# Re-ordering the beginning of a two-layer hybrid diffusion step

**Trace summary.** How to read it: one execution, slowest core, us unless ns; L and a number is a source line. 1 busy time by engine, 2 the same in 40 slices (tenths; PEclk the granted TensorE clock), 3 DMA queues, 4 the chain that set the end, 5 groups by cost and what they waited for, 6 DMA issues and landing times.

```text
span 1985.3 us, 41063 instructions
## 1 busy us (share of the span) xinstructions
PE 1824.0 (92%) x16663; PEld 1644.4 (83%) x16663; DVE 1101.7 (55%) x1617; ACT 884.8 (45%) x1322; POOL 506.3 (26%) x385
## 2 busy tenths in 40 slices
PE   4998879899999999989979889999799999999996
PEld 3996868787899999989877887879588888888885
DVE  0465678543231111035657875332488888889887
ACT  2445242232343333343532314323367677767765
POOL 0570000243356666656300004425000000000000
PEclk7999989999999999989989899999699999999998
DMA  9347232232434444424542002322678888898880
GB/s 305 110 126 226 68 107 74 84 106 91 132 87 126 126 127 146 139 70 131 173 156 77 5 4 81 116 92 86 220 262 288 299 294 304 300 323 294 287 279 32
DMA packets 225173, 315.30 MB, mean 159 GB/s; under 512 B 15615, under 2 KB 169605, under 8 KB 224901
## 3 DMA queue, kind: packets, MB, share of 16 engines
q1 hardware_dynamic: 217856, 306.22, 47.6%
q10 hardware_dynamic: 7172, 6.97, 1.3%
HBM read 311.05 MB, written 2.10 MB: 158 GB/s over the span
## 4 chain that ended last, share of the span: by engine, by line
PE 77%; DVE 12%; issue 4%; ACT 3%; DMA 2%; ACTq 1%; DVEq 0%; POOL 0%; SPq 0%
PE bank L578 75%; DVE e_w_rest L186 2%; PE bank L575 2%; DMA ring<-in_w_ada 2%; DVE S L1843 1%; ACT e_w_rounded L1541 1%; DVE hT L1625 1%; DVE hT L1619 1%; DVE cvT L1746 1%; DVE ey_rest L2120 1%; ACTq L1172 1%; DMA rows<-in_gn_b 0%; DVE U L1873 0%; DVE St L1895 0%; DVE yT L1967 0%
## 5 line engine op out<-in xcount | busy, mean ns | idle before, releaser
L2197 POOL TENSOR_TENSOR weights_rest<-ring,weights_rounded 128x512 fp32r<-128x512 f32 x344 | 464.0, 1351 | 531.8 <-ACT weights_rounded L1256 530.8
L186 DVE TENSOR_TENSOR e_w_rest<-e_raw,e_w_rounded 128x1024 fp32r<-128x1024 f32 (+1 forms) x327 | 354.3, 1132 | 76.6 <-ACT e_w_rounded L1541 74.3
L1256 ACT ACTIVATE weights_rounded<-ring 128x512 fp32r<-128x512 f32 x344 | 215.7, 630 | 368.8 <-PE bank L578 359.8
L1541 ACT ACTIVATE e_w_rounded<-e_raw 128x1024 fp32r<-128x1024 f32 (+1 forms) x327 | 314.0, 989 | 81.3 <-PE bank L578 79.4
L578 PE MATMUL bank<-h_rounded,weights_rounded 128*128 128x384 f32 x688 | 231.2, 336 | 5.0 <-DVE h_rest L1655 2.7
L578 PE MATMUL bank<-h_rounded,weights_rest 128*128 128x384 f32 x688 | 229.9, 334 | 0.0
L578 PE MATMUL bank<-h_rest,weights_rounded 128*128 128x384 f32 x688 | 229.9, 334 | 0.0
L578 PE MATMUL bank<-e_w_rounded,hG_rounded 128*128 128x512 f32 (+1 forms) x432 | 165.2, 382 | 3.9 <-DVE e_w_rest L186 2.5
L578 PE MATMUL bank<-e_w_rest,hG_rounded 128*128 128x512 f32 (+1 forms) x432 | 162.6, 376 | 0.0
L578 PE MATMUL bank<-e_w_rounded,hG_rest 128*128 128x512 f32 (+1 forms) x432 | 162.0, 375 | 0.0
L578 PE MATMUL bank<-hg_rounded,weights_rounded 128*128 128x384 f32 x384 | 144.1, 375 | 9.3 <-DVE yT L1980 4.8
(11 more groups left out here) (325 smaller groups left out, 3528.9 us busy)
## 6 DMA issues: line engine op xcount, KB each, us to landing
ring<-in_w_ada SPq DMA_DIRECT2D x96, 512.0 KB, 6.0
e_raw<-in_moe_w_down SPq DMA_DIRECT2D x90, 512.0 KB, 4.6
ring<-in_w_in SPq DMA_DIRECT2D x88, 512.0 KB, 4.7
e_raw<-in_moe_w_gate SPq DMA_DIRECT2D x72, 512.0 KB, 5.8
e_raw<-in_moe_w_up SPq DMA_DIRECT2D x72, 512.0 KB, 7.0
e_raw<-in_moe_w_gate SPq DMA_DIRECT2D x36, 384.0 KB, 4.1
e_raw<-in_moe_w_up SPq DMA_DIRECT2D x36, 384.0 KB, 4.0
ring<-in_ffn_w_gate SPq DMA_DIRECT2D x22, 512.0 KB, 4.9
```

The costliest lines, as they stand in the source:

```text
L186: eng.tensor_tensor(wl, e_raw[n % E_RAW][:, 0:kn * w], wr.bitcast(F32), ALU.subtract).then_inc(s("e_rest"), 1)
L1256: a(w_parts[n % NSLOT][0], raw, ACT.Copy).then_inc(*E.up("rounded_ready", *key))
L1541: a(e_w[n % E_PARTS][0][:, 0:kn * w], e_raw[n % E_RAW][:, 0:kn * w], ACT.Copy).then_inc(s("e_rounded"), 1)
L2197: pool.tensor_tensor(wl, raw, wr.bitcast(F32), ALU.subtract).then_inc(*E.up("rest_ready", *key))
```

**Starting point.**

- median of three runs: 1977.55 us (1976.17 to 1981.03)
- profiled execution, its own time: 1987.14 us
- span in the profile: 1985.3 us
- mean granted TensorE clock: 0.955
- PE, DVE, ACT, POOL busy: 92%, 55%, 45%, 26%
- DMA, mean over the span: 159 GB/s
- transfers of the first 80 us: 18.28 MB: 16 `w_ada` and 10 `w_in` blocks of 512 KB, x in three of 512 KB, `first` 270 KB, `second` 1,696 KB, state twice 128 KB

**Reference program.**

```python
def rmsnorm(x, g):
    return x * lax.rsqrt(jnp.mean(x * x, axis=-1, keepdims=True) + 1e-6) * g

# D_MODEL 1024, two layers, 128 context tokens (xp) and 256 latent tokens (xs)
def reference(...):
    for l in range(2):
        mod_p = silu(c_ctx) @ w_ada[l] + b_ada[l]      # 1024 -> 6 * 1024
        mod_s = silu(c) @ w_ada[l] + b_ada[l]
        xp, s_ctx = trunk_layer(xp, mod_p, zeros, None, lp, ffn)
        xs, _ = trunk_layer(xs, mod_s, state_rwkv[:, l], n_rows, lp, ffn)
    return rmsnorm(xp, final_norm), rmsnorm(xs, final_norm), states

def trunk_layer(x, mod, s0, n_rows, lp, ffn):
    sh1, sc1, g1, sh2, sc2, g2 = jnp.split(mod, 6, axis=-1)
    h = rmsnorm(x, lp["norm1"]) * (1 + sc1) + sh1
    u = h @ lp["w_in"]                   # the "z" and "cf" tiles are its first 2688 columns
    ...                                  # conv, Fourier and RWKV-7 branches, gates, w_o
    x = x + g1 * (merged @ lp["w_o"])
    h = rmsnorm(x, lp["norm2"]) * (1 + sc2) + sh2
    return x + g2 * ffn(h), s_fin        # dense SwiGLU in layer 0, top-2-of-8 experts in layer 1
```

**Change tried.** The two condition vectors get a small tile of their own, `crow`, fetched before all else and transposed alone; one sigmoid and one product (VectorE) make the condition columns from it. The sigmoid's table is loaded by a dummy operation before. x follows the first tables; layer 0's rows come behind it, layer 1's after the squares, the second table and the state after the first modulated norm; the low-rank weights of a layer are issued ahead of z block 4 and no longer ahead of block 0. On TensorE, x's transposes stand after the third of the eight modulation halves, the first norm's sum and row after the fifth, the vector rows' transposes after the sixth and seventh. Fillers (products that only keep TensorE active) leave the first norm, and 16 stand behind the turn of the modulation. VectorE multiplies x by the norm's row before the modulation arrives. ScalarE's three conversions of weights, ahead of the norm before, now stand between the groups of the modulated norm. `final_norm`'s rows, fetched but not used here, are dropped.

```diff
@@ sync
-                if key[0] == "z" and key[2:] == (0, 0):
+                if key[0] == "z" and key[2:] == (4, 0):
...
@@ tensor
             def vectors(l):
+                pe.wait_ge(*at(f"rows_in{l}"))
...
+                if (l, which) != (0, 0):
+                    filler(psum[7], 2)
                 pe.wait_ge(*at("rs_ready", l, which))
...
-                if (l, which) != (DEPTH - 1, 1):
+                if (l, which) not in ((0, 0), (DEPTH - 1, 1)):
                     filler(spare, 20)
...
                 if l == 0:
-                    pe.wait_ge(*at("cond_ready"))
-                    for i in range(4):
-                        for _ in ada(0, i):
-                            pass
+                    pe.wait_ge(*at("first_in"))
+                    pe.wait_ge(*at("crow_in"))
+                    b = begin("cvec")
+                    transpose(b[:, 0:16], crow[0:16, :], 16).then_inc(*E.fill("cvec"))
+                    pe.wait_ge(*drained("cvec"))
+                    between = {2: x_transposes, 4: lambda: norm_sum(0, 0), 5: lambda: vectors(0), 6: lambda: vectors(1)}
+                    for n, _ in enumerate(half for i in range(4) for half in ada(0, i)):
+                        if n in between:
+                            between[n]()
                     ada_turn(0, (0,))
+                    filler(psum[7], 16)
...
-                norm_sum(l, 0)
+                if l > 0:
+                    norm_sum(l, 0)
@@ scalar
+            for i, name in enumerate(("c_ctx", "c")):
+                act.dma_start(crow[8 * i:8 * i + 8, :], flat(dram[name]).rearrange("(r c) -> r c", c=P))\
+                    .then_inc(*E.up("crow_in", by=16))
             act.dma_start(first, dram["tables"][:, 0:n_first]).then_inc(*E.up("first_in", by=16))
+            for j in range(3):
+                src = dram["x_prompt"][0] if j == 0 else dram["x_sample"][0][(j - 1) * P:j * P, :]
+                act.dma_start(xin[:, j, :], src).then_inc(*E.up("x_in", by=16))
...
+            act.wait_ge(*at("zeroed", "stat"))
+            a(stat[:, 95:96], stat[:, 94:95], ACT.Sigmoid)
+            act.wait_ge(*filled("cvec"))
+            a(cond.rearrange("p k s -> p s k"), bank("cvec")[:, 0:16].rearrange("p (s k) -> p s k", s=2), ACT.Sigmoid)\
+                .then_inc(*E.up("cond_sig"))
+            rows_in(0)
             for k in range(KD):
                 act.wait_ge(*filled("xt", k))
                 a(xT[:, k, :], bank("xt", k)[:, 0:T], ACT.Copy).then_inc(*E.read("xt", k))
...
                             rounded("ffn" if which else "z", l, g, hT[:, 2 * g:2 * g + 2, :])
+                            if between and g < 2:
+                                between(g + 1)
...
                 squares(l, 0)
                 if l == 0:
+                    rows_in(1)
+                    root(l, 0)
+                    vectors(0)
+                    vectors(1)
                     ada_copies(0, (0,))
-                start_phase(("z", l), ("cf", l))
-                root(l, 0)
-                act.wait_ge(*at("modA_ready", l, 0))
-                modulate(l, 0)
+                    allowed[:] = ("z", l), ("cf", l)
+                    convert(0)
+                    act.wait_ge(*at("modA_ready", l, 0))
+                    modulate(l, 0, between=convert)
+                    act.dma_start(second, dram["tables"][:, n_first:ncols]).then_inc(*E.up("second_in", by=16))
+                    load_state(0)
+                else:
+                    start_phase(("z", l), ("cf", l))
+                    root(l, 0)
+                    act.wait_ge(*at("modA_ready", l, 0))
+                    modulate(l, 0)
@@ vector
+            def normed(l, which, meanwhile=None):
...
+                if meanwhile:
                     for g in range(4):
+                        scaled_x(l, which, g)
+                    meanwhile()
...
+                def first_modulation():
+                    dve.wait_ge(*drained("vec", 0))
+                    mixes()
+                    modulation(0, (0,))
+
                 if l == 0:
-                    modulation(0, (0,))
...
+                    normed(l, 0, meanwhile=first_modulation)
@@ gpsimd
+            pool.memset(stat[:, 94:95], 0.0).then_inc(*E.up("zeroed", "stat"))
             for l in range(DEPTH):
                 add_squares(l, 0)
-                rests(("z", l), ("cf", l), count=NSLOT)
-                x_rests("z", l)
+                if l == 0:
+                    rests(("z", l), ("cf", l), count=1)
+                    x_rests("z", l, (0,))
+                    rests(("z", l), ("cf", l), first=1, count=NSLOT)
+                    x_rests("z", l, (2,))
```

More of the change, by code:

```diff
@@ L112 @@
 }
-SHARED = (("final_norm", 8), ("c", 8), ("c_ctx", 8))
 R_LG, R_MX, R_IX, R_IF, R_D, R_P, R_OH = 24, 48, 72, 96, 120, 124, 132
@@ L221, in build @@
         cond = cut("cond", o, 16).rearrange("p (k s) -> p k s", s=2); o += 16
-        condx = cut("condx", o, 16).rearrange("p (k s) -> p k s", s=2); o += 16
         mix = cut("mix", o, 32).rearrange("p (w z) -> p w z", w=2); o += 32
@@ L234, in build @@
         rows = cut("rows", o, 4 * P).rearrange("p (g c) -> p g c", g=4)
+        crow = cut("crow", o + 4 * P, P)
         o += NZ * T
@@ L341, in build @@
                     r += n
[L342 to L345, removed]
         def v(name, l, i=0, n=1):
@@ L583, in tile, with x_transposes @@
                 return last
-            pe.wait_ge(*at("first_in"))
-            pe.wait_ge(*at("rows_in0"))
             def vectors(l):
+                pe.wait_ge(*at(f"rows_in{l}"))
                 b = begin("vec", l)
                 for g in (2 * l, 2 * l + 1):
-                    n = sum(r for _, r in VEC["AB"[g % 2]]) + (24 if g == 0 else 0)
+                    n = sum(r for _, r in VEC["AB"[g % 2]])
                     last = transpose(b[:, g * P:g * P + n], rows[0:n, g, :], n)
                 last.then_inc(*E.fill("vec", l))
[L594 to L603, removed]
+            def x_transposes():
+                pe.wait_ge(*at("x_in"))
+                for k in range(KD):
+                    b = begin("xt", k)
+                    for j in range(3):
+                        last = transpose(b[:, j * P:(j + 1) * P], xin[:, j, k * P:(k + 1) * P])
+                    last.then_inc(*E.fill("xt", k))
             def filler(b, n):
@@ L622, in norm_sum @@
                 b = begin("norm_row", l, which)
-                filler(psum[7], 2)
+                if (l, which) != (0, 0):
+                    filler(psum[7], 2)
                 pe.wait_ge(*at("rs_ready", l, which))
@@ L1169, in rows_in @@
                     r = 0
-                    for name, n in VEC["AB"[g % 2]] + (SHARED if g == 0 else ()):
-                        src = dram[name] if r >= sum(n_ for _, n_ in VEC["AB"[g % 2]]) else dram[name][l]
-                        act.dma_start(rows[r:r + n, g, :], flat(src).rearrange("(r c) -> r c", c=P))\
+                    for name, n in VEC["AB"[g % 2]]:
+                        act.dma_start(rows[r:r + n, g, :], flat(dram[name][l]).rearrange("(r c) -> r c", c=P))\
                             .then_inc(*E.up(f"rows_in{l}", by=16))
                         r += n
[L1176 to L1182, removed]
             def load_state(l):
@@ L1188, in load_state @@
                         .then_inc(*E.up("st_in", l, by=16))
-            load_state(0)
             def vectors(l):
@@ L1205, in _ @@
                 a(xT[:, k, :], bank("xt", k)[:, 0:T], ACT.Copy).then_inc(*E.read("xt", k))
-            for l in range(1, DEPTH):
-                vectors(l)
             def ada_copies(l, groups):
@@ L1278, in rounded, with modulate @@
                 a(h_parts[phase][0][:, 2 * g:2 * g + 2, :], src, ACT.Copy).then_inc(*E.up("x_rounded", phase, l, g))
-            def modulate(l, which):
+            def modulate(l, which, between=None):
                 for g in range(4):
@@ L1606, in _, with scaled_x @@
             dve.wait_ge(*E.latest())
[L1607 to L1611, removed]
+            dve.wait_ge(*at("cond_sig"))
+            tt(condp[:, :, 0:2], cond, bank("cvec")[:, 0:16].rearrange("p (s k) -> p k s", s=2), M).then_inc(*E.read("cvec"))
+            def scaled_x(l, which, g):
+                row = bank("norm_row", l, which)[:, 0:T]
+                tt(hT[:, 2 * g:2 * g + 2, :], xT[:, 2 * g:2 * g + 2, :],
+                   row.rearrange("p (a t) -> p a t", a=1).broadcast_to([P, 2, T]), M)\
+                    .then_inc(*(E.up("xn_ready", l, which, g) if g < 3 else E.read("norm_row", l, which)))
+            def normed(l, which, meanwhile=None):
                 dve.wait_ge(*drained("norm", l, which))
@@ L1615, in normed @@
                 dve.wait_ge(*filled("norm_row", l, which))
-                row = bank("norm_row", l, which)[:, 0:T]
-                if scale is None:
+                if meanwhile:
                     for g in range(4):
[L1619 to L1629, removed]
```

(42 more changed lines are left out.)

**Predicted.** Up to 67 us transfers and a chain of small steps bind the kernel, then TensorE's dense products. From 1977.55 us, -7.5 - 8.8 + 2.5 = -13.8 us gives 1963.7 us, range 1958 to 1970.

**Outcome.** Change in run time: -0.47%.

The change is faster, by less than forecast. Its median is 1968.9 us over six runs (1964.6 to 1975.58), beside 1980.62 us for the kernel before over the same number (1976.17 to 1986.12): ratio 0.9953, 95% interval 0.9931 to 0.9975. Applied to the 1977.55 us of before, that is 9.3 us less, or 1968.3 us, and by the interval between 4.9 and 13.6 us less. (The two medians by themselves are 11.7 us apart.) The forecast was 13.8 us less.

The account below looks back on a forecast made before the run.

Parts of the forecast that it names:

- the gain reaches the end: Behind the beginning: TensorE is full there, so the whole gain of 13.8 us should show in the total time.
- The failed step: Modulation's product halves at the beginning: they end at 38.5 us and not at 46.06, minus 7.5 us.
- the start before: Beginning of the kernel before: TensorE waits until 23.2 us for the last vector rows.
- The stretch behind the products: From the modulation's end to free-running dense products: minus 8.8 us for the norm, plus 2.5 for the clock.
- the norm's sum, root and row: Behind the modulation: they filled 47.74 to 56.52 us and are now done earlier, minus 8.8 us.
- a stretch of dense products at half clock: Start of the dense products: their first five to ten microseconds run at half clock, plus 2.5 us.
- The way to slower: Into the dense products: gaps keep the clock at half for 35 us or more, about 1984 us; slower 0.02.

Follow-up runs that it names:

- the last two experiments: Changed kernel with condition rows late and second table, state, low-rank weights early, ratio 0.9991 to the kernel before; changed kernel with 22 fillers for 16, one run, 1982.22 us.

**Why the prediction had the direction right and the size too large.**

**The main cause.** The gain is made before the first dense tiles. ScalarE copies the first z tile (the result of the first dense products) out at 57.59 us and not at 68.74, 11.15 us sooner, and the second at 61.76 and not at 72.90, 11.14 us sooner. With the second table, the state and the low-rank weights fetched early again the kernel lost 4.1 us at these points; with the condition rows fetched late again 3.9; with both, 5.9 at the first copy and 6.9 at the second, where a stretch at half clock is counted in. With the norm put back behind the modulation's products, with the fillers, conversions and orders that moved with it, and with layer 1's rows kept from adding a wait of their own, it lost 3.0 us. So the larger part of the gain (8.2 of 11.2 us) is there with the norm in its old place. Most of that comes from an earlier start, which frees slots of the weight ring while x is still under way, and from bytes that no longer travel ahead of the weights. What the new place of x's transposes adds to it wasn't measured by itself.

**That TensorE's products bind the kernel from there on, and the gain reaches the end, held** as far as one trace of each kernel can show it. The profiled spans end 11.5 us apart (1985.3 and 1973.8), the measured ratio of 0.9953 (0.9931 to 0.9975) is 9.3 us, and 11.15 us lies within its interval. The distance on the way was 9.3, 5.7 and 11.9 us at three points. Of that last step of 6.2 us, 4.9 lie in 48 products that ran at half clock before and at full clock after, so that a single pair of traces can't size the end to better than some microseconds.

**The failed step: the end of the modulation's products.** By that is meant the end of the eight product halves that make the shift and scale of the first norm. The forecast put it at 38.5 us, 7.5 us sooner, and named some 30 us for 8 MB of weights and x and 6.4 us for the norm's sum between the halves. Measured, they end at 41.94, 4.2 us sooner. These 3.3 us are more than the whole miss at the first z copy (13.8 forecast, 11.15 measured). The bytes do land in time: from 35 to 40 us the transfers run at 11 GB/s, and the last three halves wait for no weights. The chain does not follow them, since TensorE takes its work in order. The second and third halves must wait for their weights (the third until 18.23 us), then come x's transposes, their copies, a table load of 1.28 us, the squares and GpSimd's sums, for which TensorE stands idle for 2.27 us. Only then come the norm's sum and row, until 36.5 us and mostly at half clock, and three more halves with the rows' transposes between. TensorE's timeline of the kernel after:

```profile
24.29 1.95 PE L573 MATMUL bank<-ring,condp 128*32 128x128 f32 x64
28.52 5.82 PE L573 MATMUL bank<-first,sq 128*128 128x1 f32 x30 [2.27 <-POOL sq L2226]
34.99 1.62 PE L573 MATMUL bank<-first,rs 128*128 128x128 f32 x6 [0.66 <-DVE rs L1628]
36.54 1.94 PE L573 MATMUL bank<-ring,condp 128*32 128x128 f32 x32
```

From the end of the fifth half (26.24 us) to the start of the sixth (36.54) the norm takes 10.3 us of TensorE's order, not 6.4: the wait for the squares, the root and the row count too. With the norm out of the halves' way, and layer 1's rows fetched earlier, they ended at 37.98 us, bound by weights again. So the place among the halves costs 4.0 us at their end. The forecast's 38.5 us lies only 0.5 us behind that end without the norm: in effect it let the norm run beside the transfers, and in the trace the norm holds up the halves behind it.

The forecast also read the start before as a wait for the last vector rows until 23.2 us. The trace shows that TensorE waited 4.71 us for x until 18.19 us, transposed x until 22.8, and waited only 0.46 us for those rows; the rows' arrival came just behind work that had to be done first.

The Trainium skill, "DMA: Bandwidth & Descriptors", section "Specifications", gives some 358 GB/s as the limit of one core's traffic with HBM. The 347 GB/s of 15 to 20 us lie below it; the 394 of 5 to 10 us lie above it, so here it is no bound for every stretch. At that rate some 10 MB of weights, x and tables take 28 to 29 us, an estimate from that page; by the trace the end of the products no longer waited for them.

**The stretch behind the products was sized well, its two terms less so.** For the norm's sum, root and row, which no longer stand there, the forecast took 8.8 us off, and for a stretch of dense products at half clock it gave 2.5 back, 6.3 in all. From the end of the halves to the first z copy it went from 22.6 us (46.12 to 68.74) to 15.65, 7.0 less. The clock did fall, to half from about 50.4 to 57 us, as forecast. With six more fillers behind the modulation it stayed full, and this stretch was 14.8 us, so the half clock cost some 0.8 us and not 2.5, as the first tile waits for its inputs at either clock; the rest of the gain is then 7.8 and not 8.8. (One trace each, so to half a microsecond.) Norm and row did leave, but a new wait came up. GpSimd now takes the rests of two weight pieces (3.21 us) ahead of the third group's rest, and the dense products wait for that rest until 53.54 us. That this wait is the missing part wasn't tested.

**The way to slower did not happen.** It needed 35 us at half clock into the dense tiles. In the trace the clock was full again from 58 us on, up to 100 us. Its price of about 1984 us doesn't follow from its own figure either: 35 us at half clock would cost 17.5 us, against the 16.3 us that the forecast takes off, which gives some 1979.

**What to carry to other kernels.**

At the beginning of a kernel a full ring is idle transfer time. What consumes the first slots, here 8 KB of condition rows, should be fetched first, and what is needed last should travel last; each of the two was worth some 4 us at the first dense tiles, and both together 6 to 7 us and not 8, as one partly hides the other. A step moved off the tail into a stream of products that runs in order is paid there unless it falls into a wait: here 7.0 us came off behind the products and 4.0 were added among them. Price a beginning by a marker at the first tile that runs at the steady rate, since whole times scatter with the clock by more than such parts are worth; a tile earlier, a stretch at half clock can still lie behind the marker (here 1.0 us in two of the kernels).

**What the runs showed of the hardware that was not expected.**

The clock can stay low for 12 us although TensorE has no gap. In the kernel before, TensorE was busy all of 47 to 59 us and the clock was full only from about 59 us; until 54 us its work was the norm's sum, products of one column each. The windows of the kernel before:

```profile
47.00:50.00 3.00, 3.00 (x16) 3.00 (x16) 1.78 (x7) 1.44 (x3) 1.37 (x2) 0.50 1.09 349
...
56.00:59.00 3.00, 3.00 (x16) 3.00 (x15) 2.45 (x4) 1.33 (x3) 0.00 (x0) 0.50 0.00 1
59.00:62.00 3.00, 3.00 (x27) 3.00 (x26) 2.93 (x7) 2.91 (x6) 1.86 (x1) 0.93 0.00 0
```

And it can stay full although TensorE is nearly idle for a while. With 22 fillers in place of 16 TensorE was busy for 0.31 of the 2 us from 52 to 54 us, and the clock was 1.00; with 16 it was busy for 1.28 of them, and the clock was 0.50. What differs is the work before: the fillers had lasted until the first dense product.

The whole time goes with the mean clock. Among the 15 runs of the kernel before that stood beside the last two experiments, 1986.38 us came with 0.954 and 1971.41 us with 0.965. It isn't one to one: with the start and the transfers put back, 1977.32 and 1973.21 us both came with 0.966. That the clock is the cause of the whole scatter isn't shown.
